# Expert weights of a mixture-of-experts stage: six of eight slots filled by one transfer instead of two

**Profile.** How to read it: one execution, slowest core, us unless ns; L and a number is a source line. 1 busy time by engine, 2 the same in 40 slices (tenths; PEclk the granted TensorE clock), 3 DMA queues, 4 the chain that set the end, 5 groups by cost and what they waited for, 6 DMA issues and landing times.

```text
span 1007.9 us, 14487 instructions
## 1 busy us (share of the span) xinstructions
PE 894.7 (89%) x4962; PEld 501.0 (50%) x4962; DVE 309.9 (31%) x812; ACT 173.9 (17%) x396; POOL 160.9 (16%) x260
## 2 busy tenths in 40 slices
PE   7999998989999999999978889888898877777765
PEld 3445875544444444345755555555555544443432
DVE  6980665760111111125651111111111111111117
ACT  1222148651000000101111111111111111111110
POOL 2010014430000000000012222222222221222210
PEclk9999999999999999999999999999999999999988
DMA  8243823028322221070599999999999999999645
GB/s 301 71 82 98 103 35 157 2 74 362 128 74 73 73 80 66 16 323 21 214 384 420 419 419 422 423 418 419 424 422 418 422 421 424 423 421 425 263 181 216
DMA packets 44552, 255.36 MB, mean 253 GB/s; under 512 B 15162, under 2 KB 15690, under 8 KB 28099
## 3 DMA queue, kind: packets, MB, share of 16 engines
q1 hardware_dynamic: 34132, 244.68, 61.4%
q0 software_dynamic: 10240, 9.64, 3.7%
q10 hardware_dynamic: 144, 0.55, 0.1%
HBM read 257.32 MB, written 21.04 MB: 276 GB/s over the span
## 4 chain that ended last, share of the span: by engine, by line
PE 59%; SPq 22%; DMA 6%; DVE 5%; issue 4%; ACT 4%; ACTq 0%; DVEq 0%; POOLq 0%
PE ps L663 19%; SPq L353 9%; PE ps L802 8%; SPq L346 8%; PE ps L699 6%; PE ps L442 6%; PE ps L822 5%; DMA reg_bo<-experts 4%; PE ps L434 3%; PE ps L620 2%; ACT arena L978 2%; SPq L351 2%; PE ps L503 2%; SPq L410 1%; SPq L350 1%
## 5 line engine op out<-in xcount | busy, mean ns | idle before, releaser
L802 PE MATMUL ps<-arena,reg_a 128*64 128x256 f32 x1024 | 117.1, 380 | 10.8 <-DMA arena<-experts 8.9
L1536 DVE TENSOR_TENSOR small<-reg_u,ps 128x128 f32<-128x128 f32 x62 | 17.9, 288 | 349.0 <-ACT reg_u L1047 349.0
L663 PE MATMUL ps<-xT,arena 128*128 128x512 f32 x256 | 111.7, 594 | 2.2 <-PE ps L663 2.2
L802 PEld LDWEIGHTS ps<-arena,reg_a 128*64 128x64 f32 x1024 | 83.1, 137 | 53.5 <-issue 30.5
L1668 POOL DMA_INDIRECT ye_scratch<-reg_bo,reg_u x62 | 62.7, 1011 | 232.1 <-ACT reg_bo L1054 224.9
L663 PEld LDWEIGHTS ps<-xT,arena 128*128 128x128 f32 x256 | 48.1, 190 | 65.6 <-issue 65.6
L822 PE MATMUL ps<-arena,small 128*64 128x512 f32 x256 | 63.2, 612 | 13.9 <-DVE small L1543 13.0
L1054 ACT COPY reg_bo<-ps 128x512 f32<-128x512 f32 x62 | 36.3, 586 | 207.7 <-PE ps L822 207.7
L699 PE MATMUL ps<-reg_a,reg_bo 128*128 128x512 f32 x128 | 57.5, 607 | 2.3 <-DVE reg_bo L1373 2.3
L663 PE MATMUL ps<-reg_u,arena 128*128 128x512 f32 x128 | 57.5, 592 | 0.0
L442 PE MATMUL ps<-xT,reg_bo 128*128 128x512 f32 x128 | 55.7, 595 | 0.0
(11 more groups left out here) (277 smaller groups left out, 1160.1 us busy)
## 6 DMA issues: line engine op xcount, KB each, us to landing
arena<-experts SPq DMA_DIRECT2D x32, 2048.0 KB, 35.3
arena<-experts SPq DMA_DIRECT2D x32, 1024.0 KB, 35.0
reg_bo<-experts SPq DMA_DIRECT2D x8, 2048.0 KB, 38.4
reg_a<-experts SPq DMA_DIRECT2D x8, 2048.0 KB, 39.5
arena<-mid_w SPq DMA_DIRECT2D x8, 1792.0 KB, 7.6
xT<-experts SPq DMA_DIRECT2D x7, 2048.0 KB, 36.5
x<-experts SPq DMA_DIRECT2D x7, 2048.0 KB, 38.4
reg_bo<-experts SPq DMA_DIRECT2D x8, 1024.0 KB, 38.4
```

The costliest lines, as they stand in the source:

```text
L663: m = pe.matmul(ps[bank][:, :], w[:, (o + c) * P:(o + c + 1) * P], rhs[:, c, :], start=(c == 0), stop=(c == nk - 1))
L802: m = pe.matmul(ps[2 + c % 2][64 * h:64 * h + 64, 0:DE], xgT[:, x, BLK * (c % 2):BLK * (c % 2 + 1)], gates[k][:, x * 512 + h * DE:x * 512 ...
```

**Old kernel.**

- median of 3 runs: 1009.16 us (1006.41 to 1009.58)
- the profiled execution, its own time: 1009.67 us
- its span in the profile: 1007.9 us
- TensorE busy with matmuls: 894.7 us, 89%
- VectorE, ScalarE, GpSimd busy: 309.9, 173.9 and 160.9 us
- moved by DMA: 255.36 MB in 44552 packets, mean 253 GB/s
- queue that SyncE fills (q1): 34132 packets, 244.68 MB
- down, gate and up issue lines on the chain that ended last: L353 9%, L346 8%

**Computes.**

```python
def run_block(args):
    rows, e = args
    xb = x_pad[rows]
    hb = jax.nn.silu(xb @ w_gate[e]) * (xb @ w_up[e])   # 1024 -> 256
    return hb @ w_down[e]                               # 256 -> 1024

yb = lax.map(run_block, (row_tok.reshape(n_blocks, EXPERT_BLOCK), blk_expert))
y_assign = yb.reshape(cap, D)[dest].astype(f32) * w_s[:, None]
out = jax.ops.segment_sum(y_assign, tok_s, num_segments=N)
```

**Change tried.** For slots 0 to 5, SyncE waits until the down product that last used the slot is done, and issues one transfer of all 24 KB of each row, with one semaphore, the one that the gate-up product waits on. TensorE's wait before the down product stays for slots 6 and 7 alone, whose fills are as before. The first fills of slots 0 to 5 are merged as well.

```diff
@@ -231,6 +231,7 @@
         gates = [arena[:, EW * i:EW * i + GU] for i in range(4)] + [reg_bo[:, 0:GU], reg_a[:, 0:GU], x1[:, :], xT[:, :]]
         downs = ([arena[:, EW * i + GU:EW * (i + 1)] for i in range(4)] +
                  [reg_bo[:, GU:EW], reg_a[:, GU:EW], None, down_7])
+        slots = [arena[:, EW * i:EW * (i + 1)] for i in range(4)] + [reg_bo[:, 0:EW], reg_a[:, 0:EW]]
@@ -353,6 +354,11 @@
             def expert(e, k, need):
+                if k < 6:
+                    if need is not None:
+                        sp_.wait_ge(s_dn, need)
+                    sp_.dma_start(slots[k], a["experts"][rows_of(e), :]).then_inc(s_wg[k], 16)
+                    return
                 if need is not None:
                     sp_.wait_ge(s_gu, need)
                 gate_part(e, k)
@@ -813,7 +819,8 @@
             def down(i, c):
                 n, k = UN * i + c, c % NSLOT
-                pe.wait_ge(s_wd[k], WD[k] * i + WD[k] * (c // NSLOT + 1))
+                if k >= 6:
+                    pe.wait_ge(s_wd[k], WD[k] * i + WD[k] * (c // NSLOT + 1))
                 pe.wait_ge(s_he, n + 1)
```

**After the run.** Run time went up by 3.0%.

The merged kernel takes 1037.82 us (median of 4 runs, 1037.2 to 1040.88) against 1008.91 us before: ratio 1.0297, 95% interval 1.027 to 1.0324. The profiled execution took 1037.2 us, its span is 1035.4 us. That is far outside the range of 1001 to 1013.5 us.

The account below looks back on a forecast made before the run. The prediction took the expert-weight stream to bound the kernel from 500 to about 940 us. Fewer packets took 3.6 us off, the last block's wait put 2.6 us on: about 1 us faster, 1008.0 us, range 1001 to 1013.5 us.

Parts of the forecast that it names:

- The stage is bound by the stream of weights: From 500 to about 940 us: expert weights bound the kernel, DMA engines full at 421 GB/s between 600 and 800 us.
- The 24 KB rows hold up the token gathers besides: Expert stage: long weight rows also delay token gathers, adding a little more to 2.6 us at the end; 1012.5 us.
- the rival: Expert stage: packets cost nothing once engines are full, and 24 KB rows delay gathers; 1012.5 us; slower had chance 0.27.
- the tail's 2.6 us: Last block, 61: gate-up products must await the down weights too, starting 2.6 us later, and everything behind moves along.
- Fewer packets save 3.6 us: Expert stage, 44 merged fills: 396 packets per engine go, at an estimated 9 ns each, saving 3.6 us.
- The last block must await its down part, 2.6 us: Block 61, merged slot: gate-up products wait for down weights landing at 967.0 us, not from 964.47; 2.6 us later.
- The later release of the slots is hidden: Expert stage: slots freed 3.5 us later cost nothing, hidden by landing times of 38 us and more.
- About 1 us faster in sum: Whole kernel: 3.6 us off and 2.6 us on, giving 1008.0 us; chance of faster 0.33, same 0.40.

**Why the prediction was wrong.**

**The main cause.** The kernel got 29 us slower because 24 KB rows in the weight queue delay the token gathers that share the DMA engines. A gather feeds a loop with a single buffer: TensorE turns the tokens of two blocks, GpSimd issues the next gather 2.3 us later, the tokens land, TensorE turns them. Before, a gather landed 10.0 us after its issue (11.0 at most), so the loop needed 12.3 us, and TensorE's own work for two blocks took 14.0 us: the loop was hidden, with 1.7 us to spare. With 24 KB rows, where TensorE waited, it was about 14.0 us from a gather's issue to its turn (12.4 to 15.4), and 2.3 + 14.0 is the 16.3 us that then typically lay between two turns. Over the stage the mean period rose from 14.7 to 15.6 us, and 30 periods make 26 of the 27 us by which the last turn moved (968.1 to 995.0 us).

The size of the delay fits a count. In the kernel before, 14 gathers and 29 scatters left 4330 packets in their queue, about 128 + 16 for a gather: on each of 16 engines 8 rows and a completion. If each of these 9 lets about one weight row go first, a row of 913 ns in place of one of 614 or 313 (mean 464) adds an estimated 9 x 0.45 = 4.0 us: measured were 4.0. With rows of 1842 ns, in the run with fills by 64 rows, it would add 12.4 us: measured were 12.7 (landing after 22.7 us). The trace doesn't tell the engine of a packet, so the order on one engine isn't shown.

A loop of 15.6 us costs so much because TensorE lived on a lead. The weights of two blocks are 6.29 MB and took about 15.5 us at the 406 GB/s of their queue. Before, TensorE took 14.0 us for two blocks until 806 us and used up what the filled slots held ready; only then did it fall to the pace of the weights. In the merged kernel it kept to 15.6 us on the mean, never used the lead up, and had it still to work off when the last weights had landed.

**What shows it.** With the 24 KB row described as two pieces of 12 KB, and all else as in the merged kernel (one transfer, one semaphore, late release; it reads other weights, as many bytes), the kernel took 1011.94 us in place of 1037.82, and one wait on a gather was left, of 1.5 us. With three pieces of 8 KB it took 1014.78 us. Without the gathers, all blocks on the first tokens, the merged kernel took 988.66 us and the kernel before 989.69: the loss needs both the long rows and the gathers. The trace of the merged kernel shows it too. In it the periods from turn to turn repeat as about 15.4, 16.7, 16.2 and 13.9 us: one in four is free, and two of the eight slots are still filled by rows of 16 KB and less. From 640 us to the last weights, the SyncE queue's packets beside the gathers of the free periods took 317 to 351 ns on average, beside the others 865 to 942. Once the last weights had landed, at 960.1 us, every period was 13.9 us.

**The sum of the loss.** TensorE waited 36.3 us for gathers, and no longer the 17.1 us that it had waited for weights: 19.2 us. Its busy time rose from 894.7 to 904.0 us, 9.3 us more for the same 4962 products. The granted clock was 0.95 in the window from 600 to 700 us of the merged kernel and 1.00 in the kernel before; the timeline shows turns that ran at half speed behind a wait (1.97 us in place of 1.09):

```profile
809.41 1.97 PE L795 MATMUL ps<-small,reg_a 128*128 128x128 f32 x8 [2.68 <-DMA reg_a<-x_scratch,reg_u]
...
826.14 1.09 PE L795 MATMUL ps<-small,reg_a 128*128 128x128 f32 x8
```

0.95 of full speed as a mean is some time at 1.2 GHz among 2.4 GHz. 19.2 + 9.3 is 28.5 us, against 27.5 us between the spans. That the waits brought the lower clock wasn't tried by itself.

**The forecast, step by step.**

- "The stage is bound by the stream of weights": right for the kernel before, and the step that failed for the changed one. It was taken as the only bound that matters. TensorE ran at 14.0 us for two blocks, the gather loop behind it at 12.3, and longer rows on the DMA engines that both queues share moved the loop to 16.3.
- "The 24 KB rows hold up the token gathers besides": the mechanism was named, as part of the rival, and priced at "a little more" than the tail's 2.6 us. This is the term that was mis-sized: it cost 29 us. The price was never worked out. It needed the gathers' landing time (10.0 us), the time from turn to issue (2.3) and the period (14.0), all in the trace before. They leave 1.7 us of room, against the 4.0 us that 24 KB rows added to a gather.
- "Fewer packets save 3.6 us": right in kind. Without gathers the last weights' end moved from 946.6 to 941.7 us. In the packet records one row of 24 KB takes 913 ns, rows of 16 and 8 KB together 614 + 313: 14 ns less, for 8 rows an engine and 44 blocks an estimated 4.9 us. With the gathers the end moved from 966.6 to 960.1 us; there the unequal finish of the engines may have a part too. But the stage no longer ended with the weights, so it was worth nothing.
- "The last block must await its down part, 2.6 us": right. With two transfers again but the merged kernel's release and wait, the kernel took 1011.6 us, 2.2 above the kernel before, and the last gate-up products began 3.4 us later.
- "The later release of the slots is hidden": right. In that same run it cost nothing that shows beyond the tail, and in the merged kernel TensorE never waited for weights.
- "About 1 us faster in sum": where there are no gathers, the medians differ by that (988.66 against 989.69 us), but the single runs of the two overlap, so a gain isn't shown. With them, the kernel was 29 us slower.

The Trainium skill, "DMA: Bandwidth & Descriptors", Queues, rings and completion order, says that each DMA engine takes turns between the queues it has work for, at packet granularity. The traces agree in direction: the longer a row of the one queue, the later the other queue's small rows. The page counts 9 to 17 descriptors to a packet. The estimate above, of one weight row to each small packet, fits the landing times; how many rows pass in one turn no run here shows.
"Perfetto Trace Analysis" of the Trainium skill, Optimizing DMA Performance, advises large descriptors where DMA engines are the bound. By that rule the kernel would have gained. Here the last weights did come earlier, but the kernel with the gather beside them was 29 us slower.

**What to carry to other kernels.**

Where a bulk stream and small, latency-bound transfers share the DMA engines, the bulk row's length can be part of the small transfer's latency. Before making rows longer, take the small transfer's loop from the trace (issue to landing, plus landing to next issue) and hold it against the period that hides it: here 12.3 of 14.0 us. One transfer in place of two kept the loop hidden here when its rows were described in pieces of 12 KB (1011.94 us), but it won nothing over two transfers.

**What the runs showed of the hardware.**

- A transfer to 64 of the 128 partitions ran each 24 KB packet at half rate (1842 against 913 ns), and the full DMA engines moved 239 GB/s in place of 415 (600 to 800 us). Here two halves by rows were no substitute for one transfer: 1371 us in place of 1038.
- In this kernel the pieces of a transfer that aren't contiguous in memory became packets of their own (8192 and 12288 B in the packet records, where a whole row was one of 24576 B), and they cost little: 418 GB/s with 8 KB, 421 with 12 KB.
- The 16 DMA engines didn't finish a stream together. In the kernel before, the mean DMA share was 1.00 from 920 to 940 us, then 0.63 and 0.23 in the next stretches of 10 us, and from 958 to 964 us only two weight rows were in flight: the stream ended with the slowest engines.
- Taking the gathers away brought the last weights 20 us earlier (966.6 to 946.6 us), more than was expected from their few MB. Why they cost the stream so much, and why some engines lag, stays open.
